# Smaller pieces for the first weight load and the last result columns of a four-layer fp32 stack

## The diff under test

The identity (the first 128 columns of the constants) is issued first on the SyncE queue and no longer on ScalarE's. The first granule comes in two transfers of 512 KB with a semaphore each, and ScalarE and VectorE take one pair of activation blocks, then one half of the weights, then the next. In FfnDown's last half of columns TensorE finishes the first 128 tokens (m = 0) before it begins the others; the add over the second half of columns is in three pieces (m = 0, 1024 columns; m = 1, twice 512 columns), and Store issues one 1 MB, one 512 KB and two 256 KB transfers behind them. The same FfnDown code serves both feed-forward layers; the stage behind the first one waits for the piece that frees its PSUM banks.

```diff
+        e.s_opening = Signal(ctx, nc, "s_opening", 16)
+        e.s_part = Signal(ctx, nc, "s_part")
...
+    def opening(self, j):
+
+        return self.g0 == 0 and isinstance(j, int) and j == 0
+
     def split_hi(self, act, j, slot, rounds, n=GRAN):
         e = self.e
-        act.wait_ge(self.load[slot].sem, self.load[slot].at(rounds))
+        if not self.opening(j):
+            act.wait_ge(self.load[slot].sem, self.load[slot].at(rounds))
         for b in range(2):
+            if self.opening(j):
+                self.prep.turn_hi(act, 0, (b,))
+                part = (e.s_opening, self.load[0])[b]
+                act.wait_ge(part.sem, part.at(1))
...
+            if self.opening(j):
+                self.prep.turn_lo(dve, 0, (b,))
...
-            if not self.fetched(j):
+            if self.opening(j):
+                dst = e.RAW[0][:].rearrange("p (k n) -> p k n", n=w)
+                sp.dma_start(dst[:, 0:2], self.view(c, q)[:, 0:2]).then_inc(e.s_opening.sem, 16)
+                sp.dma_start(dst[:, 2:4], self.view(c, q)[:, 2:4]).then_inc(e.s_load[0].sem, 16)
+            elif not self.fetched(j):
...
     def before_load(self, sp, j):
         e, i = self.e, self.e.i
+        if j == 0:
+            sp.dma_start(e.CT[:, 0:P], i["consts"][:, 0:P]).then_inc(e.s_ident.sem, 16)
...
-        act.dma_start(e.CT[:, 0:P], i["consts"][:, 0:P]).then_inc(e.s_ident.sem, 16)
...
-        for q in range(4):
-            cols = slice(q * CHUNK, (q + 1) * CHUNK)
-            sp.wait_ge(*self.final[q])
-            sp.dma_start(dst[:, :, cols], e.X[:, :, cols]).then_inc(self.out.sem, 16)
+        for part, (m, lo, hi) in enumerate(((slice(0, MT), 0, 2), (slice(0, 1), 2, 4), (slice(1, 2), 2, 3), (slice(1, 2), 3, 4))):
+            cols = slice(lo * CHUNK, hi * CHUNK)
+            sp.wait_ge(self.evac.sem, self.evac.at(part + 1))
+            sp.dma_start(dst[:, m, cols], e.X[:, m, cols]).then_inc(self.out.sem, 16)
...
     def carry_vector(self, dve):
-        self.add(dve, 1)
+        dve.wait_ge(self.part.sem, self.part.at(1))
+        self.add(dve, 0, 2, 2).then_inc(self.evac.sem, 1)
+        dve.wait_ge(self.part.sem, self.part.at(2))
+        self.add(dve, 1, 2, 1).then_inc(self.evac.sem, 1)
+        dve.wait_ge(self.used.sem, self.used.at(2 * FT))
+        self.add(dve, 1, 3, 1).then_inc(self.evac.sem, 1)
...
+        for k in range(2):
+            pe.wait_ge(self.lo.sem, self.lo.at(final * 8 + 6 + k + 1))
+            last = self.products(None, 1, 0, hh, hl, 2 + k, at(1, k), 0, final=(k == 1))
+        last.then_inc(self.part.sem, 1)
+        if self.next.prep is not None:
+            self.next.prep.turn(pe, 0)
+        for k in range(2):
+            last = self.products(None, 1, 1, hh, hl, 2 + k, at(1, k), 0, final=(k == 1), part=self.part if k else None)
+            last.then_inc(self.used.sem, 1)
+        if self.next.prep is not None:
+            self.next.prep.turn(pe, 1)
```

More of the change, by code:

```diff
@@ L564, in banks, with freed @@
         return slice(at, at + 2)
+    def freed(self, c):
+        return self.evac.sem, self.evac.at(self.last + c)
     def ready(self):
@@ L670, in tensor @@
             w, banks = self.widths[c], self.banks(c)
-            if q == 0 and (c >= 2 or self.behind):
+            if q == 0 and c >= 2:
                 pe.wait_ge(self.evac.sem, self.evac.at(c - 1))
+            elif q == 0 and self.behind:
+                pe.wait_ge(*self.prev.freed(c))
             for b in range(2):
@@ L834, in __init__ @@
         super().__init__(e, prev, 0)
-        self.final = prev.ready()
-        self.out = e.s_out.mark()
+        self.out, self.evac = e.s_out.mark(), prev.evac
         e.s_out.advance(4)
@@ L929, in before_hi @@
     def before_hi(self, act, q):
-        if self.lead is None or q in self.lead.before:
+        if q in self.lead.before[1:]:
             self.turn_hi(act, q)
@@ L954, in pool, with turn_hi @@
         pass
-    def turn_hi(self, act, q):
+    def turn_hi(self, act, q, parts=(0, 1)):
         e = self.e
-        for b in (2 * q, 2 * q + 1):
+        for b in (2 * q + part for part in parts):
             act.wait_ge(self.turned.sem, self.turned.at(b + 1))
@@ L968, in turn_hi, with turn_lo @@
             ins.then_inc(self.ahi.sem, 1)
-    def turn_lo(self, dve, q):
+    def turn_lo(self, dve, q, parts=(0, 1)):
         e = self.e
-        for b in (2 * q, 2 * q + 1):
+        for b in (2 * q + part for part in parts):
             dve.wait_ge(self.ahi.sem, self.ahi.at(b + 1))
@@ L2294, in __init__, with freed @@
         self.evac = e.s_evac.mark()
-        e.s_evac.advance(2)
+        self.part = e.s_part.mark()
+        e.s_evac.advance(4)
+        e.s_part.advance(2)
         self.BANK = (prev.bank(0), prev.bank(1)), (6, 4)
     def ready(self):
-        return [(self.evac.sem, self.evac.at(1 + q // 2)) for q in range(4)]
+        return [(self.evac.sem, self.evac.at((1, 1, 4, 4)[q])) for q in range(4)]
+    def freed(self, c):
+        return self.evac.sem, self.evac.at(c + 1)
     def tiles(self, j):
@@ L2373, in vector, with add, products @@
         body(final)
[L2374 to L2379, removed]
+        dve.wait_ge(self.used.sem, self.used.at(2 * FT - 2))
         for m in range(MT):
-            x = e.X[:, m, h * 2 * CHUNK:(h + 1) * 2 * CHUNK]
-            b = self.BANK[m][h]
-            ins = e.nc.vector.tensor_tensor(x, x, e.PS[:, b:b + 2, :].rearrange("p b n -> p (b n)"), ALU.add)
+            ins = self.add(dve, m, 0, 2)
         ins.then_inc(self.evac.sem, 1)
+    def add(self, dve, m, chunk, n):
+        x = self.e.X[:, m, chunk * CHUNK:(chunk + n) * CHUNK]
+        b = self.BANK[m][chunk // 2] + chunk % 2
+        return self.e.nc.vector.tensor_tensor(x, x, self.e.PS[:, b:b + n, :].rearrange("p b n -> p (b n)"), ALU.add)
     def carry_vector(self, dve):
-        self.add(dve, 1)
-    def products(self, kk, h, m, hh, hl, q, s, at, first=False, final=False):
+        dve.wait_ge(self.part.sem, self.part.at(1))
[4 more added lines that the diff above has]
+        self.add(dve, 1, 3, 1).then_inc(self.evac.sem, 1)
+    def products(self, kk, h, m, hh, hl, q, s, at, first=False, final=False, part=None):
         e = self.e
@@ L2393, in products @@
         for b in range(2):
+            if b and part is not None:
+                last.then_inc(part.sem, 1)
             w = slice(at + b * CHUNK, at + (b + 1) * CHUNK)
@@ L2426, in tensor @@
         hh, hl = self.tiles(final)
[L2427 to L2434, removed]
+        at = lambda h, k: (2 * (2 + h) + k) % HL
+        for k in range(2):
+            pe.wait_ge(self.lo.sem, self.lo.at(final * 8 + 4 + k + 1))
+            for m in range(MT):
+                last = self.products(None, 0, m, hh, hl, 2 + k, at(0, k), 0, final=(k == 1))
+            last.then_inc(self.used.sem, 1)
[5 more added lines that the diff above has]
+            self.next.prep.turn(pe, 0)
+        for k in range(2):
+            last = self.products(None, 1, 1, hh, hl, 2 + k, at(1, k), 0, final=(k == 1), part=self.part if k else None)
+            last.then_inc(self.used.sem, 1)
+        if self.next.prep is not None:
+            self.next.prep.turn(pe, 1)
 class Recurrent:
```

## The computation

```python
mem_n = rms_norm(mem, mem_norm_gain)
for i in range(2):                                  # first_block
    h = rms_norm(x, norm_gain[i])
    ...
    y_m = memory_attention(m_q, mem_n, mem_w_kv[i], mem_qk_gain[i])
    ...
    x = x + jnp.einsum('bsc,cd->bsd', y, w_out[i])
for i in range(2):                                  # second_block
    h = rms_norm_2(x, norm_mix[i])
    mix = attention_mixer(h, ...) if i == 0 else recurrent_mixer(h, ...)
    x = x + mix
    x = x + swiglu(rms_norm_2(x, norm_ffn[i]), ffn_w_gate[i], ffn_w_up[i], ffn_w_down[i])
def swiglu(h, w_gate, w_up, w_down):
    return (jax.nn.silu(h @ w_gate) * (h @ w_up)) @ w_down
```

## The kernel as it stood

| what | before |
|---|---|
| time, median of 3 runs | 3060.61 us (3060.23 to 3063.63) |
| profiled execution, its own time | 3061.52 us |
| span of the profile | 3059.7 us |
| TensorE (PE) busy | 3032.6 us, 99% of the span |
| VectorE (DVE) / ScalarE (ACT) busy | 1721.3 us, 56% / 1545.0 us, 50% |
| HBM read / written | 548.14 MB / 2.10 MB |
| last product issued at, ended at | 3052.33 us, about 3052.73 us |
| a 128x128 by 128x512 product, at 13.07 to 17.34 us / from 18.9 us on | 0.63 us / 0.39 us |

### Profiler output for the unedited kernel

The page is one execution under the profiler, slowest core; times in us unless marked ns, Lnnn a source line. Parts: engine busy times, 40 slices in busy tenths (PEclk is TensorE's granted clock), DMA queues, the critical chain, the costliest instruction groups (busy, mean ns, idle before and its releaser), DMA issues.

```text
span 3059.7 us, 37388 instructions
## 1 busy us (share of the span) xinstructions
PE 3032.6 (99%) x14291; PEld 2533.0 (83%) x14291; DVE 1721.3 (56%) x2008; ACT 1545.0 (50%) x2124; POOL 289.1 (9%) x212
## 2 busy tenths in 40 slices
PE   8999999999999999999999999999999999999999
PEld 7888888988888878888888888888888888888887
DVE  5556655589555675544444455568855444444554
ACT  5546555555554664544444444467845434444443
POOL 1042200145000340000000000001000000000000
PEclk9999999999999999999999999999999999999999
DMA  8664344555445533556655555565455556555553
GB/s 288 215 221 157 128 135 164 161 186 174 149 152 183 189 127 135 181 187 195 191 184 187 192 192 192 192 207 164 144 200 180 193 178 197 187 182 199 194 193 138
DMA packets 256801, 551.84 MB, mean 180 GB/s; under 512 B 9680, under 2 KB 42704, under 8 KB 245936
## 3 DMA queue, kind: packets, MB, share of 16 engines
q1 hardware_dynamic: 255760, 548.72, 54.1%
q0 software_dynamic: 752, 1.48, 0.2%
q10 hardware_dynamic: 176, 0.07, 0.0%
HBM read 548.14 MB, written 2.10 MB: 180 GB/s over the span
## 4 chain that ended last, share of the span: by engine, by line
PE 62%; DVE 2%; ACT 1%; issue 0%; POOL 0%; DVEq 0%; ACTq 0%
PE psum L2270 31%; PE psum L2396 16%; PE psum L685 11%; PE psum L2522 2%; DVE weights_lo L519 1%; PE psum L2239 1%; PE psum L1999 1%; PE psum L905 0%; ACT weights_hi L511 0%; ACT proj L1415 0%; DVE stats L1344 0%; PE psum L1375 0%; PE psum L1403 0%; ACT L1159 0%; DVE proj L1175 0%
## 5 line engine op out<-in xcount | busy, mean ns | idle before, releaser
L519 DVE TENSOR_TENSOR weights_lo<-weights,weights_hi 128x1024 fp32r<-128x1024 f32 (+2 forms) x1016 | 1278.8, 1270 | 1064.3 <-ACT weights_hi L511 1062.8
L511 ACT ACTIVATE weights_hi<-weights 128x1024 fp32r<-128x1024 f32 (+2 forms) x1016 | 1053.1, 1047 | 1175.3 <-PE psum L685 534.4
L685 PE MATMUL psum<-weights_hi,act_hi 128*128 128x512 f32 (+3 forms) x1952 | 766.9, 393 | 4.8 <-DVE weights_lo L519 4.6
L685 PE MATMUL psum<-weights_hi,act_lo 128*128 128x512 f32 (+3 forms) x1952 | 751.4, 385 | 0.0
L685 PE MATMUL psum<-weights_lo,act_hi 128*128 128x512 f32 (+3 forms) x1952 | 750.5, 384 | 0.0
L2270 PE MATMUL psum<-weights_hi,act_hi 128*128 128x512 f32 x1408 | 550.4, 391 | 0.0
L2270 PE MATMUL psum<-weights_hi,act_lo 128*128 128x512 f32 x1408 | 548.7, 390 | 0.0
L2270 PE MATMUL psum<-weights_lo,act_hi 128*128 128x512 f32 x1408 | 548.3, 389 | 0.0
L685 PEld LDWEIGHTS psum<-weights_hi,act_hi 128*128 128x128 f32 x1952 | 367.8, 188 | 76.5 <-issue 10.9
L685 PEld LDWEIGHTS psum<-weights_hi,act_lo 128*128 128x128 f32 x1952 | 367.7, 188 | 68.2
L685 PEld LDWEIGHTS psum<-weights_lo,act_hi 128*128 128x128 f32 x1952 | 368.4, 189 | 63.0
(11 more groups left out here) (257 smaller groups left out, 1892.0 us busy)
## 6 DMA issues: line engine op xcount, KB each, us to landing
weights<-in_ffn_w_gate SPq DMA_DIRECT2D x88, 1024.0 KB, 5.2
weights<-in_ffn_w_up SPq DMA_DIRECT2D x88, 1024.0 KB, 5.1
weights<-in_ffn_w_down SPq DMA_DIRECT2D x88, 1024.0 KB, 4.8
weights<-in_odd_w_in SPq DMA_DIRECT2D x40, 1024.0 KB, 5.1
weights<-in_even_w_in SPq DMA_DIRECT2D x36, 1024.0 KB, 5.0
weights<-in_w_out SPq DMA_DIRECT2D x32, 1024.0 KB, 5.0
weights<-in_rnn_w_in SPq DMA_DIRECT2D x32, 1024.0 KB, 5.4
weights<-in_attn_w_qkv SPq DMA_DIRECT2D x24, 1024.0 KB, 5.1
```

What stands on the lines that cost most here:

```text
L511: e.nc.scalar.activation(e.WH[(2 * slot + b) % HL][:, 0:n // 2], e.RAW[slot][:, b * n // 2:(b + 1) * n // 2], ACT.Copy).then_inc(self.hi.s ...
L519: e.nc.vector.tensor_tensor(e.WL[s][:, 0:n // 2], e.RAW[slot][:, b * n // 2:(b + 1) * n // 2], e.WH[s][:, 0:n // 2].bitcast(F32), ALU.subt ...
L685: last = e.nc.tensor.matmul(e.PS[:, banks.start + m, 0:w], a, x, start=(kk == 0 and n == 0), stop=(kk == KT - 1 and n == 2))
```

## Expected

TensorE is busy for 99% of the span, so only the two ends could gain: 3060.6 - 2.3 (opening) - 2.85 (end) = 3055.5 us, range 3053.4 to 3058.3.

## On the chip

The edit hardly moved the run time (-0.15%).

The changed kernel took 3056.11 us (median of 20 runs, 3054.87 to 3058.41), the kernel before 3060.70 us (20 runs beside them, 3059.47 to 3063.95). The ratio is 0.9985 with a 95% interval of 0.9979 to 0.9991: 0.15% faster, 4.6 us, and clear of zero. The profiled execution took 3055.20 us, its span is 3053.4 us against 3059.7.

A forecast was written before the change was run, and what follows sets the result against it.

The forecast's parts named there:

- The identity is the gate of the opening, and behind it the memory chunk: Opening: identity issued first moves the gate from 7.11 to about 4 us; the memory chunk then limits at about 5.7.
- One pair of activations and half a granule instead of the whole: Opening: ScalarE's smaller pieces bring the first product to about 10.1 us, 2.3 us saved, if half a granule lands by 7.7.
- the memory chunk's landing: Opening: the chunk, issued half a microsecond after the identity, becomes the limit at about 5.7 us.
- The stores become one unbroken stream of 5.5 us that sets the end: End: 2.1 MB at about 385 GB/s from 3050.5 to 3056.0 us instead of near 3058.9; 2.85 us saved.
- The last add: End: after the last product only a 512-column add follows, about 0.6 us, where 2.35 us of adds stood before.
- The boundary behind the first down projection costs nothing: First down projection to recurrent projection: adds are finer, but TensorE didn't wait there, so nothing is counted.
- The stream behind the opening is bound by TensorE and simply moves up: Work after the opening: TensorE sets its pace, so it starts earlier by the opening's gain of 2.3 us.
- A different pace of the first products could move it by a microsecond: First products, 0.63 us each against 0.39 later: a warmer or colder TensorE could shift the time a microsecond either way.

## Looking back

### Why the prediction was right

The main cause of the measured outcome is that both ends of the program got shorter, and the work between them stayed the same: the first weight product starts 2.0 us earlier (10.53 instead of 12.51 us), and from the start of the last product to the end of the span it is 4.4 instead of 7.4 us. Together these are 5.0 us; the measured difference of the medians is 4.6 us, with an interval of 2.8 to 6.4 (3056.11 against 3060.70 us). With each part alone in the old kernel the medians fell by 1.4 us (opening, 3059.66 against 3061.02) and 2.8 us (end, 3058.22 against 3061.02), neither of them clear of zero by itself; what shows the two parts is the distances inside the traces. The 7.4 us at the end stand in every trace with the old end (7.3 to 7.4), the 4.4 us in both traces with the new end as it is in the change. The forecast was 3055.5 us; the measured median is 0.6 us above it.

- *The identity is the gate of the opening, and behind it the memory chunk.* Right. The identity was forecast for about 4 us, by a small transfer that had taken 3.0 us beside large ones; issued first it took 2.0 us and was there at 2.81. These 1.2 us bought nothing, as the chunk came at 6.1 us, 0.4 us later than forecast. With the identity moved alone, the first product started at 11.47 us.
- *One pair of activations and half a granule instead of the whole: first product at 10.1, 2.3 us saved.* The mechanism was right and the size 0.3 us too large: 10.53 and 2.0 us. The forecast's own terms gave 12.51 - 10.1 = 2.4 us. The term off is the memory chunk's landing, 6.1 instead of 5.7 us: it took 4.9 us from its issue, with the 64 KB of identity issued ahead of it, and 4.5 us before. The steps behind it were right within 0.1 us, and the first half of the weights landed at 7.6 us, before ScalarE came to it at 8.07. A miss of 0.3 us is less than the scatter from one execution to the next: the first product started at 12.51, 13.21 and 13.26 us in three traces with the old opening and at 10.43, 10.53 and 10.82 us in three with the new one. With the first granule in two transfers and split pair by pair, but the identity left in its old place, the way from the gain transpose to the first product was 4.6 us instead of 5.4.
- *The stores become one unbroken stream of 5.5 us that sets the end, 2.85 us saved.* Right, with 3.0 us measured. The stream ran 5.4 us at about 390 GB/s. With the first megabyte left out, the end came 3.6 us behind the start of the last product instead of 4.4, so it is the stream and not the add that ends last. The last add took 0.69 us, 0.6 were forecast.
- *The boundary behind the first down projection costs nothing.* Right: in the old kernel with only the new end (order of token blocks, adds and stores), the place relative to the kernel before was -2.3 us (behind it) on both sides of it.
- *The stream behind the opening is bound by TensorE and simply moves up.* This held for the work, but not for single executions. In the profiled one 1.5 us of the lead went at 221 to 240 us and 1.7 us came at 1150 to 1167, each where the granted clock fell to 0.50 (1.2 GHz) in one of the two traces. The forecast named the clock only at the opening.
- *A different pace of the first products could move it by a microsecond.* It happened: the slow pace ended after 3.1 us of products in the changed kernel's trace and after more than 5.2 us before, which gave 0.9 us on top. But the changed kernel without its first store, whose opening is the same, ran all twelve products slowly and had a lead of only 1.6 us at 56 us. The old kernel with only the new opening had the early end again. So two of three traces with this opening have this part of the lead, and it can't be counted on. That the slow pace is TensorE's lower level is read from the spacing, 0.43 against 0.23 us; the profile's granted clock is 1.00 there. The Trainium skill, page "TensorE: Matmul & The Clock Gate", section "Back-to-back issue gap", gives as the gap between isolated matmuls 512 columns over 1.2 GHz, or over 2.4 GHz plus 2.5 ns, which is 0.427 or 0.216 us; the 0.43 us of the slow pace agrees with the first, and the 0.23 us behind it is 0.01 us above the second.

Not settled is whether the change makes the fall of the clock at 221 us more frequent. It is there in four traces (the changed kernel, and the old one with only the new opening, only the new end or only the identity moved) and absent in four (the kernel before, the changed one without its first store, and the old one with only the first granule split or with the new end whose adds wait for the last product), and kernels with the old and with the new opening are on both sides. The four without it aren't free of falls: the granted clock from 1110 to 1120 us is 0.83 to 0.92 in all four of them, and 1.00 in the four others.

### What to carry to other kernels

When the busiest engine fills 99% of the span, look at what lands last before its first product and what chain runs after its last. Where a gap parts the stores, as here, adding while the products still run closes it (1.6 of the 3.0 us won at the end), and smaller last pieces give the rest. Once the stores form one stream without a gap, that stream is the limit, as it was here, and not the last add. Judge such a change by distances inside the trace, and its whole time by many runs.

### What was not expected of the hardware

- The granted clock of TensorE falls to 0.50 while the engine is busy. In four traces it fell at 32 products of only 15 columns, with TensorE busy throughout. In the changed kernel and in the old kernel with only the new opening it fell less than a microsecond behind the last of them (in the changed kernel they start from 217.9 to 221.3 us, and the granted clock from 222 to 224 us is 0.51) and cost 1.5 us. In the old kernel with only the new end and in the one with only the identity moved it fell while they still ran (with the new end the 32 took 4.98 us instead of 3.75), stayed low for longer (0.53, 0.50, 0.50 and 0.77 in the four windows of 2 us from 224 to 232 us), and cost 3.1 us. In the other four traces the same products weren't followed by a fall. That the narrow products bring it about isn't shown; no run left them out.
- A fall behind a wait may cost next to nothing: the kernel before has a clock of 0.83 at 1110 to 1120 us. The lead of the changed kernel, whose clock is 1.00 there, grew by 1.6 us, and shrank again by 1.4 us where the changed kernel waited 2.05 us at 1138 us for ScalarE and the kernel before only 0.63 us. The next one, at 1150 to 1160, cost 1.7 us. These falls are of the order of the scatter of the whole times, 3059.47 to 3063.95 and 3054.87 to 3058.41 us, and are the likely cause of it; no run isolated them.
- The identity's landing on ScalarE's queue, beside a weight granule of 1 MB, varied from 6.70 to 7.85 us over four traces with the old place of the issue. At the front of SyncE's queue it landed at 2.80 to 2.88 us in four traces. The gate is then the memory chunk, whose transposes began at 6.03 to 6.42 us in these four, so that 0.4 us of scatter stand there instead of 1.15 us.
